# Expert routing searched in pairs, 15 thresholds a round, with all pairs but the first placed inside the expert stage

### Which function is being tuned?

```python
h2 = rms_norm(x, norm2_g)
logits = einsum('bsd,de->bse', h2, w_router)
aff = softmax(logits, axis=-1)                       # 16 experts
gates, idx = top_k(aff.transpose(0, 2, 1), 512)      # per expert: 512 of 4096 tokens
xin = h_flat[flat]                                   # gather
a = einsum('becd,edf->becf', xin, w_gate)
u = einsum('becd,edf->becf', xin, w_up)
y = einsum('becf,efd->becd', silu(a) * u, w_down) * gates[..., None]
out = zeros.at[flat].add(y)                          # scatter-add
x = x + out
```

### Which lines change?

The search now handles two experts at a time, untransposed, with 15 thresholds a round and 7 rounds. Pair 0 (experts 0 and 1) is searched ahead of the expert stage: VectorE compares, four TensorE matmuls with a matrix of ones sum over the partitions and part of the columns, and VectorE adds the last 8 columns. The seven other pairs are searched inside experts 0, 2, ..., 12: VectorE compares and counts, and TensorE adds over partitions with one small matmul after every third product group. The affinities of experts 2 to 15 are computed after the token numbers of expert 0. Compaction and gather of experts 2 to 15 move: during an odd expert x, those of x + 1 come first (compaction on TensorE after product group 4) and then those of x + 2 (after product group 12). The f32 weight loads of expert x + 2 stay behind the gathers of iteration x in GpSimd's order. Blank lines and parts that only repeat are cut below; "..." marks a cut.

```diff
--- before.py
+++ after.py
-N_ROUND = 14
+N_ROUND = 7
+N_MID = 15
...
+        tots = cpsb[:, 32:32 + 2 * N_MID]
+        ccp, ppp = cpsb[:, 64:128], cpsb[:, 128:192]
+        tot8 = cpsb[:, 256:256 + 16 * N_MID]
...
+        def F_aff_dve(e, x0, x1):
+            e.tensor_tensor(out=affT[:, x0:x1, :], in0=lg_all[:].rearrange("p i e -> p e i")[:, x0:x1, :],
+                            in1=sm[:, None, :].to_broadcast([128, x1 - x0, NT]), op=ALU.mult).then_inc(f_aff, 1)
+        def S_begin_dve(e, p):
+            step(e, e.memset(got[0][:, :, N_MID:N_MID + 1], 0.0))
+            base = cst[:, None, C_IOTA + 1:C_IOTA + 1 + N_MID].to_broadcast([128, 2, N_MID])
+            step(e, e.tensor_scalar(out=mid[:], in0=base, scalar1=1.0 / 16, scalar2=None, op0=ALU.mult))
+        def S_count_dve(e, p, r):
+            if p == 0:
+                e.tensor_tensor(out=cmpb[:], in0=affT[:, 0:2, None, :].to_broadcast([128, 2, N_MID, NT]),
+                                in1=mid[:, :, :, None].to_broadcast([128, 2, N_MID, NT]), op=ALU.is_ge).then_inc(f_cnt, 1)
+            else:
+                step(e, e.tensor_tensor(out=cmpb[:], in0=affT[:, 2 * p:2 * p + 2, None, :].to_broadcast([128, 2, N_MID, NT]),
+                                        in1=mid[:, :, :, None].to_broadcast([128, 2, N_MID, NT]), op=ALU.is_ge))
+                step(e, e.tensor_reduce(out=cntf[:], in_=cmpb[:].rearrange("p e k i -> p (e k) i"), axis=AX.X, op=ALU.add))
+                e.tensor_copy(out=cntb[:], in_=cntf[:]).then_inc(f_cnt, 1)
+        def S_pass_dve(e, p, r):
+            g0, g1_ = got[r % 2], got[(r + 1) % 2]
+            e.wait_ge(f_tot, N_ROUND * p + r + 1)
+            if p == 0:
+                step(e, e.tensor_reduce(out=tot[:], in_=tot8.rearrange("p (k i) -> p k i", i=8), axis=AX.X, op=ALU.add))
+            t_ = (tot[:] if p == 0 else tots).rearrange("p (e k) -> p e k", e=2)
+            step(e, e.scalar_tensor_tensor(out=g0[:, :, 0:N_MID], in0=t_, scalar=float(CAP), in1=mid[:], op0=ALU.is_ge, op1=ALU.mult))
+            e.tensor_reduce(out=g1_[:, :, N_MID], in_=g0[:], axis=AX.X, op=ALU.max).then_inc(f_lo, 1)
+            e.wait_ge(f_lo, N_ROUND * p + r + 1)
+            if r + 1 < N_ROUND:
+                base = cst[:, None, C_IOTA + 1:C_IOTA + 1 + N_MID].to_broadcast([128, 2, N_MID])
+                step(e, e.scalar_tensor_tensor(out=mid[:], in0=base, scalar=16.0 ** -(r + 2),
+                                               in1=g1_[:, :, N_MID:N_MID + 1].to_broadcast([128, 2, N_MID]), op0=ALU.mult, op1=ALU.add))
+        def S_select_dve(e, p):
+            e.tensor_tensor(out=sel[:], in0=affT[:, 2 * p:2 * p + 2, :],
+                            in1=got[N_ROUND % 2][:, :, N_MID:N_MID + 1].to_broadcast([128, 2, NT]), op=ALU.is_ge).then_inc(f_sel, 1)
+        def S_slots_dve(e, p):
+            o = slice(2 * p * NT, 2 * (p + 1) * NT)
+            sel_ = sel[:].rearrange("p e i -> p (e i)")
+            e.wait_ge(f_pp, p + 1)
+            step(e, e.tensor_tensor_scan(out=csum[:], data0=cst[:, C_RESET:C_RESET + 2 * NT], data1=ccp,
+                                         initial=0.0, op0=ALU.mult, op1=ALU.add))
+            step(e, e.tensor_tensor(out=slot[:], in0=csum[:], in1=ppp, op=ALU.add))
...
+            e.tensor_copy(out=slb[:, o], in_=shi[:]).then_inc(f_sl, 1)
+            e.wait_ge(f_sl, p + 1)
+        def S_total_pe(e, p, r):
+            e.wait_ge(f_cnt, N_ROUND * p + r + 1)
+            if p == 0:
+                for q in range(4):
+                    ins = e.matmul(tot8, lhsT=ones_b, rhs=cmpb[:].rearrange("p e k (q i) -> p (e k) q i", q=4)[:, :, q, :],
+                                   start=(q == 0), stop=(q == 3))
+            else:
+                if r == 0:
+                    e.wait_ge(g_cs, 2 * p)
+                    e.wait_ge(f_sl, p)
+                ins = e.matmul(tots, lhsT=ones_b, rhs=cntb[:], start=True, stop=True)
+            ins.then_inc(f_tot, 1)
+        def S_place_pe(e, p):
+            e.wait_ge(f_sel, p + 1)
+            e.wait_ge(f_lo, N_ROUND * (p + 1))
+            e.matmul(ccp, lhsT=ones_b, rhs=sel[:].rearrange("p e i -> p (e i)"), start=True, stop=True)
+            e.matmul(ppp, lhsT=pre_b, rhs=sel[:].rearrange("p e i -> p (e i)"), start=True, stop=True).then_inc(f_pp, 1)
         def F_dve(e):
-            def step(ins):
-                nv[0] += 1
-                ins.then_inc(f_v, 1)
-                e.wait_ge(f_v, nv[0])
             E_done(e)
             e.wait_ge(const_ld, 16)
-            step(e.tensor_reduce(out=mx[:], in_=lg_all[:], axis=AX.X, op=ALU.max))
-            step(e.tensor_tensor(out=sh[:], in0=lg_all[:], in1=mx[:, :, None].to_broadcast([128, NT, NE]), op=ALU.subtract))
+            step(e, e.tensor_reduce(out=mx[:], in_=lg_all[:], axis=AX.X, op=ALU.max))
+            step(e, e.tensor_tensor(out=lg_all[:], in0=lg_all[:], in1=mx[:, :, None].to_broadcast([128, NT, NE]), op=ALU.subtract))
             e.wait_ge(f_exp, 1)
-            step(e.tensor_reduce(out=sm[:], in_=sh[:], axis=AX.X, op=ALU.add))
...
+            step(e, e.tensor_reduce(out=sm[:], in_=lg_all[:], axis=AX.X, op=ALU.add))
+            step(e, e.reciprocal(out=sm[:], in_=sm[:]))
+            F_aff_dve(e, 0, 2)
+            S_begin_dve(e, 0)
+            e.wait_ge(f_aff, 1)
             for r in range(N_ROUND):
-                g0, g1_ = got[r % 2], got[(r + 1) % 2]
...
+                S_count_dve(e, 0, r)
+                S_pass_dve(e, 0, r)
+            S_select_dve(e, 0)
+            S_slots_dve(e, 0)

         def F_act(e):
...
-            e.activation(out=sh[:], in_=sh[:], func=AF.Exp).then_inc(f_exp, 1)
...
+            e.activation(out=lg_all[:], in_=lg_all[:], func=AF.Exp).then_inc(f_exp, 1)
+        def F_vals_pool(e, x0, x1, n):
+            r_ = r1[:, 0:x1 - x0, :]
+            e.wait_ge(f_aff, 1 if x0 == 0 else 2)
+            e.tensor_copy(out=vals[:, x0:x1, :, 2], in_=affT[:, x0:x1, :]).then_inc(f_pool, 1)
+            e.wait_ge(f_pool, n + 1)
+            e.tensor_tensor(out=r_, in0=affT[:, x0:x1, :], in1=vals[:, x0:x1, :, 2], op=ALU.subtract).then_inc(f_pool, 1)
+            e.wait_ge(f_pool, n + 2)
+            e.tensor_copy(out=vals[:, x0:x1, :, 3], in_=r_).then_inc(f_pool, 1)
+            e.wait_ge(f_pool, n + 3)
+            e.tensor_tensor(out=r_, in0=r_, in1=vals[:, x0:x1, :, 3], op=ALU.subtract).then_inc(f_pool, 1)
+            e.wait_ge(f_pool, n + 4)
+            e.tensor_copy(out=vals[:, x0:x1, :, 4], in_=r_).then_inc(f_pool, 1)

...
+            F_vals_pool(e, 0, 2, 3)

         def F_pe(e):
             E_done(e)
-            e.wait_ge(f_aff, 1)
...
             for r in range(N_ROUND):
-                if r:
...
+                S_total_pe(e, 0, r)
+            S_place_pe(e, 0)
...
             F_pool(e)
             G_gather(e, 0)
+            F_vals_pool(e, 2, NE, 8)
             G_gather(e, 1)
             for x in range(NE):
+                for y in (x + 1, x + 2):
+                    if x % 2 == 1 and y < NE:
+                        G_gather(e, y)
                 if x + 2 < NE:
-                    G_gather(e, x + 2)
...
+        def searched(x):
+            return x // 2 + 1 if x % 2 == 0 and x + 2 < NE else None
+        def G_side_pe(e, x, q):
+            p = searched(x)
+            if x == 0 and q == 0:
+                G_compact_pe(e, 1)
+            if p is not None and q % 3 == 2 and q // 3 < N_ROUND:
+                S_total_pe(e, p, q // 3)
+            if p is not None and q == 22:
+                S_place_pe(e, p)
+            if x % 2 == 1 and q == 4 and x + 1 < NE:
+                G_compact_pe(e, x + 1)
+            if x % 2 == 1 and q == 12 and x + 2 < NE:
+                G_compact_pe(e, x + 2)
...
-                for fh in range(2):
...
+                for q in range(16):
+                    i = 24 * x + q
+                    f = q // 2
+                    if i >= 5:
+                        bank_free(e, i - 5)
+                    for c in range(8):
+                        ins = e.matmul(psG[i % 5][:], lhsT=wgu[2 * k_ + q % 2][:, c, f * 128:(f + 1) * 128], rhs=xT[:, c, :],
+                                       start=(c == 0), stop=(c == 7))
+                    ins.then_inc(g_pu if q % 2 else g_pa, 1)
+                    G_side_pe(e, x, q)
                 if x + 1 < NE:
                     G_tr_pe(e, x + 1)
                 e.wait_ge(g_at, 8 * (x + 1))
                 G_loaded(e, x, 1)
-                for sc in range(4):
...
+                for q in range(16, 24):
+                    sc, ch = (q - 16) // 2, q % 2
+                    i = 24 * x + q
+                    bank_free(e, i - 5)
+                    for fc in range(8):
+                        ins = e.matmul(psG[i % 5][:], lhsT=aT[:, fc, sc * 128:(sc + 1) * 128], rhs=wdn[k_][:, fc, ch * 512:(ch + 1) * 512],
+                                       start=(fc == 0), stop=(fc == 7))
+                    ins.then_inc(g_dn, 1)
+                    G_side_pe(e, x, q)

...
```

(156 more changed lines are left out.)

45 lines of the change are left out of this document (3 added, 42 removed).

### What does the profiler show before the change?

One profiled execution on the slowest core, in us unless ns is written; L12 is line 12 of the kernel. 1 busy time (PEld: TensorE's weight loads), 2 busy tenths in 40 slices (PEclk: granted clock), 3 DMA queues, 4 the chain that ended last, 5 costly groups with the idle time before them and its releaser, 6 DMA issues.

```text
span 2167.4 us, 42016 instructions; the slowest of 8 cores (2144.3 to 2167.4 us)
## 1 busy us (share of the span) xinstructions
PE 1970.9 (91%) x14163; PEld 1084.5 (50%) x14163; DVE 982.9 (45%) x1676; ACT 1036.7 (48%) x1694; POOL 579.0 (27%) x688
## 2 busy tenths in 40 slices
PE   5999998999999988777789997469999999999997
PEld 4964444457444455444456664434444444444443
DVE  3658995451000067776677774653222232222211
ACT  5557777862233358778735556213222222222321
POOL 4336663111111110112143331223131222313221
PEclk9999999999999967988899999579999999999999
DMA  9639999999998796878766764918999999899994
GB/s 244 206 72 137 141 128 154 146 160 153 160 173 149 139 214 162 178 137 162 125 198 226 249 210 156 225 47 158 251 196 216 247 145 259 179 219 190 239 163 65
DMA packets 140191, 378.07 MB, mean 174 GB/s; under 512 B 14544, under 2 KB 57680, under 8 KB 124368
## 3 DMA queue, kind: packets, MB, share of 16 engines
q0 software_dynamic: 58688, 170.69, 51.7%
q1 hardware_dynamic: 68912, 192.11, 29.6%
q10 hardware_dynamic: 12384, 12.58, 1.9%
HBM read 395.00 MB, written 157.29 MB: 255 GB/s over the span
## 4 chain that ended last, share of the span: by engine, by line
PE 74%; DVE 8%; ACT 5%; issue 5%; DMA 4%; POOL 3%; DVEq 0%; POOLq 0%; another core or an unknown queue 0%; ACTq 0%; SPq 0%
PE ps_psA L500 15%; PE ps_psG L1817 10%; PE ps_psG L1795 10%; PE ps_psG L1801 10%; PE ps_psA L496 6%; PE ps_psX L1390 5%; POOL sb_t L708 3%; PE ps_psE L1407 2%; PE ps_yd L910 2%; PE ps_sps L879 2%; ACT sb_ptn L1180 2%; DVE sb_stg L682 2%; DMA sgT<-sb_stg 1%; DMA sb_wbf<-w_in 1%; PE ps_tpF L1378 1%
## 5 line engine op out<-in xcount | busy, mean ns | idle before, releaser
L500 PE MATMUL ps_psA<-sb_hT,sb_wbf 128*128 128x512 bf16 x2304 | 526.8, 381 | 11.5 <-ACT sb_stg L611 6.0
L500 PEld LDWEIGHTS ps_psA<-sb_hT,sb_wbf 128*128 128x128 bf16 x2304 | 225.7, 98 | 275.8 <-issue 16.5
L1894 DVE TENSOR_TENSOR sb_actT<-sb_sa,ps_psG 128x512 bf16<-128x512 f32 x128 | 88.0, 688 | 474.9 <-PE ps_psG L1801 474.9
L1795 PE MATMUL ps_psG<-sb_xinT,sb_wgu 128*128 128x512 bf16 x1024 | 241.8, 379 | 1.0 <-DVE sb_xinT L1866 1.0
L1801 PE MATMUL ps_psG<-sb_xinT,sb_wgu 128*128 128x512 bf16 x1024 | 241.9, 379 | 0.0
L1841 ACT ACTIVATE sb_sa<-ps_psG 128x512 f32<-128x512 f32 x128 | 76.4, 597 | 317.1 <-PE ps_psG L1795 317.1
L1817 PE MATMUL ps_psG<-sb_wdn,sb_actT 128*128 128x512 bf16 x1024 | 224.5, 380 | 1.2 <-DVE sb_actT L1894 1.2
L1729 POOL DMA_INDIRECT out<-sb_yst,sb_idx_all x64 | 101.0, 1578 | 304.2 <-ACT sb_yst L1857 294.6
L1801 PEld LDWEIGHTS ps_psG<-sb_xinT,sb_wgu 128*128 128x128 bf16 x1024 | 100.2, 98 | 120.8
L1817 PEld LDWEIGHTS ps_psG<-sb_wdn,sb_actT 128*128 128x128 bf16 x1024 | 99.8, 98 | 119.3 <-issue 2.8
L1795 PEld LDWEIGHTS ps_psG<-sb_xinT,sb_wgu 128*128 128x128 bf16 x1024 | 99.0, 98 | 118.6 <-issue 1.2
(11 more groups left out here) (161 smaller groups left out, 3052.5 us busy)
## 6 DMA issues: line engine op xcount, KB each, us to landing
sb_wgu<-wcv SPq DMA_DIRECT2D x36, 1024.0 KB, 17.6
sb_xt<-x SPq DMA_DIRECT2D x64, 512.0 KB, 5.7
qkT<-sb_stg SPq DMA_DIRECT2D x80, 256.0 KB, 10.8
wcv<-w_gate POOLq DMA_DIRECT2D x72, 256.0 KB, 10.0
wcv<-w_up POOLq DMA_DIRECT2D x72, 256.0 KB, 6.7
wcv<-w_down POOLq DMA_DIRECT2D x72, 256.0 KB, 7.7
sb_wdn<-wcv SPq DMA_DIRECT2D x18, 1024.0 KB, 19.1
sgT<-sb_stg SPq DMA_DIRECT2D x64, 256.0 KB, 7.0
```

The costliest lines, as they stand in the source:

```text
L500: ins = e.matmul(ps[:], lhsT=wb_[:, c, j * 128:(j + 1) * 128], rhs=hT[:, c, tb * 512:(tb + 1) * 512], start=(c == 0), stop=(c == 7))
L1795: ins = e.matmul(pa[:], lhsT=wgu[2 * k_][:, c, fsl], rhs=xT[:, c, :], start=(c == 0), stop=(c == 7))
L1894: e.tensor_tensor(out=actT[x % 2][:, 4 * fh + fc, :], in0=sa[q % 3][:], in1=psG[i % 5][:], op=ALU.mult).then_inc(g_at, 1)
```

### How fast was the old version?

| what | value |
|---|---|
| time, median of 3 | 2181.31 us (2180.48 to 2184.57) |
| profiled execution: time / span of its slowest core | 2168.94 us / 2167.4 us |
| mean granted TensorE clock on that core | 0.948 |
| TensorE matmul busy | 1970.9 us (91%) |
| VectorE busy | 982.9 us (45%) |
| ScalarE busy | 1036.7 us (48%) |
| GpSimd busy | 579.0 us (27%) |
| the engine time of one 128x512 product group (L1795, L1801, L1817) | 379 to 380 ns a matmul as listed, 8 in a group; 1.73 us a group on the chain |
| VectorE, one 128x512 multiply from PSUM (L1894) | 688 ns |
| 1372 to 1410 us: granted clock | 0.50 |
| 1410 to 1420 us: DMA share | 0.10 |
| 1452 to 1800 us: TensorE busy, granted clock, DMA share | 338.77 of 348 us, 0.99, 0.92 |

### Faster or slower?

New time over old: 1.0324, so slower.

The changed kernel takes 2254.12 us, median of 4 runs (2239.67 to 2261.17), beside 2180.98 us for the kernel before (median of 4: the three of the table ahead and one more): ratio 1.0324, 95% interval 1.0296 to 1.0352. The profiled execution takes 2239.67 us, against 2168.94 before. In some executions of any kernel one die shows a lower granted clock and takes longer: the ratios leave these executions out, the medians of the experiments hold them too, and on the chip of the first four experiments every execution was of this kind, the kernel before included, so from there only waits in the traces are read, on the cores of the other die.

A forecast was written before the change was run, and what follows sets the result against it. Bounds: the serial search ahead of the experts; TensorE in the expert stage, DMA close behind. Terms -13 + 28 + 8 + 5 = +28 us gave 2209 us, range 2170 to 2232.

The forecast's parts named there:

- Ahead of the experts: Before the expert stage: first gather issued 25 us earlier, but queued behind expert 0's down weights, so only 13 us gained.
- The stalls: Expert stage: gathers of experts 2 and 8 wait behind f32 weights in their queue, costing 10 and 18 us.
- VectorE and TensorE in the expert stage: Seven even experts: VectorE's counting delays copies of transposed rows, 8 us in all; small matmuls on TensorE cost 5 us.
- The strongest way to the other side: Gathers don't wait behind weights: 25 us gained, 13 us paid, 2169 us; faster by over 0.2% had chance 0.2.

The follow-up runs named there:

- the first four experiments: Change with down weights behind gathers, without expert-stage search work, with both; kernel before with gathers moved: 2239.77, 2274.55, 2249.07, 2422.14 us, none read.

### Why was the prediction wrong in its size?

**The main cause.** The change handles two experts at a time in the search and, with that, issues the gathers of the later experts' token rows later. It costs 3.2% (2254.12 us against 2180.98) because the gathers of the token rows of experts 2 and 8 are issued behind those experts' f32 weights in GpSimd's queue, and TensorE waits for them. The kernel before with nothing but the new places of the gathers takes 1.0312 times its time (interval 1.0267 to 1.0358); the whole change takes 1.0324 times. With only the down weights of these two experts put behind the gathers the change takes 1.0114 (1.0051 to 1.0177), and the waits of both experts, up to 28.4 and 25.4 us, are gone. The parts add up, as an estimate over runs on different chips: 64.4 us for the new places of the gathers, 14.3 gained ahead of the experts, 7.7 for VectorE and 11.4 for TensorE make 69.2 of the 73.1 us. What is left at 1.0114, some 25 us, is more than the last three of these parts explain (4.8 us), and stays open.

**Ahead of the experts: the sum was right, as far as the trace shows.** The prediction was that 25 us less up to the first gather would give only 13 us, as that gather shares its queue with expert 0's down weights. Measured were 20.8 us up to the gather and 14.3 us up to the first transposes (median core, 61.0 against 75.3 us). The weights take 54.4 us to land, to about 1424 us, and the first transposes follow at 1429.5. A round takes 3.7 us where 3.5 was estimated. The affinity step hardly became shorter (3.51 us instead of 4.22). That the queue is what took the rest is read from these times; no run moved expert 0's weights.

**The stalls: right mechanism, size missed. This is the step that failed.** The prediction was that the gathers of experts 2 and 8 wait behind their own weights in GpSimd's queue and land about 4 us after them; it took 10 us for expert 2, without working it out, and 18 for expert 8, 28 in all. On the slowest core of the profiled execution they are 23.6 and 25.4 us, and 49.1 us more for gathered rows in all than before. What was left out: when the gate and up products of the expert before end, SyncE's loads of the next expert start (1512.38 us, the moment at which TensorE begins to wait), and the two queues share the DMA engines. Rows of the DMA queues on core 6, 1514 to 1524 us (packets, MB, share of 16 engines; q0 is GpSimd's queue, q1 SyncE's):

```profile
q0 software_dynamic: 429, 0.85, 58.4%
q1 hardware_dynamic: 200, 1.51, 45.3%
```

From 1496 to 1512 us the first of them had 103.2%, which is full, for itself. The gather landed some 13 us after the down weights (at about 1536 and 1523 us), where the prediction had 4. A gather that is nearly through when SyncE starts waits 3 us (core 2), one that isn't waits 24. With SyncE's loads of experts 3 and 9 held until the transposes are done, the longest waits were 15.4 and 15.9 us and the kernel took 2216.48 us, ratio 1.019 (1.0109 to 1.0272), so these loads are part of the stalls and the weights ahead of the gather are the rest. The Trainium skill, on the page "DMA: Bandwidth & Descriptors", section "Queues, rings and completion order", says that an SDMA engine goes round-robin over the queue rows that have work, a packet at a time; by that rule loads in another queue take from a gather ahead of them in time, and the shares above and the held loads agree.

For expert 8 the prediction took three readings from the kernel before: down weights issued 28.4 us ahead of the transposes, landing 42.4 us after issue, and the gather some 4 us behind. In the changed kernel these loads are issued at 1794.6 us and the transposes could start at 1817.5, only 22.9 us later; the loads land after 31.4 us, at 1826.0; and the gather lets the transposes start at 1842.9, about 17 us behind them. So the issue was 5.5 us worse, the landing 11.0 us better and the gather 12.7 us worse than forecast: 18 became 25.4 us. (The time 1784.8 us, at which the prediction put these transposes in the kernel before, is the start of the last of them; the first starts at 1782.1.)

Not all cores wait alike, and the loads of the other queue are not the whole reason. Expert 2's down weights landed 18.7 us after issue on a core that then waited 2.8 us (core 5), 21.8 us on one that waited 11.0 (core 7), and 33.4 and 34.4 us on two that waited 23.6 and 28.4 (cores 6 and 4). What slows the same loads in an equally full queue isn't shown.

**VectorE and TensorE in the expert stage: VectorE right, TensorE low.** The prediction had 8 us for copies of transposed rows held up by the counting, and the trace has 7.7 us, 7 waits of 1.1. It had 5 us for small matmuls; they are 49 of 178 ns and 14 of 193 ns, 11.4 us. With the search work left out and the down weights behind the gathers the ratio was 1.0041 (1.0024 to 1.0059), against 1.0114 (1.0051 to 1.0177) with the down weights moved alone. That pair gives no clean price: the intervals overlap, and without the search work TensorE waited 21.2 us for VectorE's copies on the slowest core, a wait that the change has only for 7.7 us. The search work is not the main cost, since the long waits stay when it alone is left out (up to 28.6 us) and come back without it in the kernel before with late gathers (12.1 to 29.4 us); its own price isn't sharply measured.

**The range.** The forecast was 2209 us, from 2170 to 2232, and the median was 2254.12. The profiled executions show the terms: the slowest core took 2238.0 us against 2167.4, 70.6 us more where 28 were forecast. Of the 42.6 us missed, 21.1 are the waits for gathered rows (49.1 instead of 28), 6.4 the small matmuls (11.4 instead of 5), 1.3 the smaller gain ahead of the experts on that core (11.7 instead of 13), and 13.8 lie ahead of the router logits (1365.9 against 1352.1 us), in stages whose code is the same. No run was made for this last part, and its cause stays open, but it need not be the change's: the last of the eight cores got there at 1355.7 us before the change, at 1356.7 us with the down weights behind the gathers, at 1357.7 with SyncE's loads held, and at 1363.2 in the kernel before with late gathers. Cores that come late to this point tend to have the long waits (1354.5 us and later: 11.0 to 28.4 us for expert 2; up to 1347.4 us: 2.8 to 6.8), so late cores may lose twice; that is a reading of one trace and wasn't tested.

**The strongest way to the other side** was that gathers don't wait behind weights in their queue, with 2169 us. It is ruled out: the gathers for expert 2 are issued from 1496.3 us on and land 35.6 us later, behind weights that land 33.4 us after their issue at 1489.4, and with those weights issued behind them the wait is gone.

### What carries over to other kernels?

Before a gather is moved later, list what its queue will hold at the new place, and what will start in the other queues if it is not back in time. A small transfer that TensorE needs soon belongs ahead of large loads that are needed later; here, putting the down weights of two experts behind their gathers took the ratio from 1.0324 to 1.0114. A saving in front of a stage is worth only what the transfers of that stage allow: of 20.8 us up to the first gather, 14.3 arrived at TensorE. And when an experiment leaves work out, look at its own trace for new waits before its time is taken as the price of that work.

### What did the runs show of the hardware that was not expected?

VectorE's time for the affinities hardly depends on how many there are, and seems to depend on what GpSimd does beside it. In the changed kernel 64 elements per partition take 3.51 us while GpSimd runs its casts, and 448 elements take 0.90 us later. The line's instructions on core 6 (duration in ns: least, median, most; first and last start), and the timelines of VectorE and GpSimd:

```profile
L1520 DVE TENSOR_TENSOR sb_affT<-sb_lg_all,sb_sm x2: 900/2205/3510, 1370.6 to 1412.1; 128x64 f32<-128x64 f32 x1, 128x448 f32<-128x448 f32 x1
```

```profile
1370.59 3.51 DVE L1520 TENSOR_TENSOR sb_affT<-sb_lg_all,sb_sm 128x64 f32<-128x64 f32 x1
...
1371.28 1.65 POOL L1638 CAST sb_vals<-sb_cst 128x512 bf16<-128x512 f32 x1
1372.63 1.71 POOL L1639 CAST sb_vals<-sb_cst 128x512 bf16<-128x512 f32 x1
```

The VectorE instruction ends within 0.3 us of the last cast, so the eighth of the elements brought only 0.7 us (4.22 us for 512 before, where the same casts ran beside it; another two-input VectorE operation on 512 elements, with no cast beside it, took 0.69 us). The Trainium skill, page "SBUF — State Buffer", section "SBUF: two separate sides", calls the port pair that VectorE and GpSimd share an exclusive lock, held for a whole instruction, when a VectorE operation has two SBUF inputs and GpSimd reads SBUF. The two durations fit that; the order doesn't as it is listed, since the page gives the pair to whichever instruction starts first and VectorE's is listed 0.45 us ahead of GpSimd's first cast (1370.59 and 1371.04 us; GpSimd's times are rough). No run here moved the casts, so the cause isn't shown.
